# w_down of experts 2 to 30 issued on ScalarE's DMA queue, gate and up alone on the sync queue

### Which function is being tuned?

```python
# D = D_EXPERT = 1024, N_EXPERTS = 32, TOP_K = 4, 256 tokens
logits = h @ w_router + b_router
top_vals, top_idx = lax.top_k(logits, TOP_K)
gates = jax.nn.softmax(top_vals, axis=-1)
# for each expert e, for the tokens that chose it:
gu = xb @ w_gate_up[e] + b_gate_up[e]             # 1024 -> 2048
g = jnp.minimum(gu[:, ::2], SWIGLU_LIMIT)
up = jnp.clip(gu[:, 1::2], -SWIGLU_LIMIT, SWIGLU_LIMIT)
act = g * jax.nn.sigmoid(g * SWIGLU_ALPHA) * (up + 1.0)
y = act @ w_down[e] + b_down[e]                   # 1024 -> 1024, times the gate, added to the token
```

### Which lines change?

ScalarE issues w_down of experts 2 to 30, unit 0 ahead of the copy of y and unit 1 behind it; SyncE issues gate and up. Pairs 1 and 13 (last_but_two) load gate and up for the pair after them in 2 MiB parts where they did so in 4 MiB units. The first half of x comes in two quarters, the second of them behind the first piece of w_in.

```diff
-    BOUND = (E // 2 - 1, E // 2 - 2, E - 1, E // 2)
+    BOUND = (E // 2 - 1, E // 2 - 2, E - 1, E // 2 - 3)
...
-        load_x(0)
+        load_x(0, HALF // 2, x_in[0])
         w_in_v = w_in[0].rearrange("(k p) n -> p k n", p=P)
         for k in range(KD):
             sp.dma_start(w_in_sb[:, k, FW:INW], w_in_v[:, k, FW:INW]).then_inc(win_in[k], 16)
+            if k == 0:
+                load_x(HALF // 2, HALF, x_in_q)
             if k == 2:
-                sp.wait_ge(x_in[0], 16 * NT)
-                load_x(1)
+                sp.wait_ge(x_in_q, 16 * NT)
+                load_x(HALF, D, x_in[1])
...
-        next_dn(0, 1)
-        with sp.Fori(1, MIXED) as g:
+        for p in range(2):
+            next_gu(1, p)
+        with sp.Fori(2, MIXED) as g:
             for p in range(2):
                 next_units(g, p)
-                next_dn(g, p)
         for p in range(2):
-            next_gu(MIXED, p, range(2 - p))
-            next_dn(MIXED, p)
-            next_gu(MIXED, p, range(2 - p, GU_UNITS))
+            next_gu(MIXED, p)
         last_pair = load_count(sp, 0)
         last_but_one = load_count(sp, 1)
-        with sp.Fori(MIXED + 1, last_but_one) as g:
+        last_but_two = load_count(sp, 3)
+        with sp.Fori(MIXED + 1, last_but_two) as g:
             for p in range(2):
-                next_dn(g, p)
                 next_units(g, p)
-        next_dn(last_but_one, 0)
+        for p in range(2):
+            next_gu(last_but_two, p)
         next_gu(last_but_one, 0)
-        next_dn(last_but_one, 1)
         next_gu(last_but_one, 1, range(1))
...
-        def iteration(g, p, last=False):
+        def iteration(g, p, last=False, loads=True):
...
+            if loads:
+                a.wait_ge(dn_used, 2 * DN_UNITS * g + DN_UNITS * p + 1)
+                load_dn(a, (2 * g + (p + 1)) % E, 0)
             a.wait_ge(dn_used, 2 * DN_UNITS * g + DN_UNITS * (p + 1))
             copy(y_sb[:, :], bank[3][:, :]).then_inc(y_copied, 1)
+            if loads:
+                load_dn(a, (2 * g + (p + 1)) % E, 1)
...
         for p in range(2):
-            iteration(0, p)
+            iteration(0, p, loads=p == 1)
...
-        iteration(last_pair, 0)
+        iteration(last_pair, 0, loads=False)
```

More of the change, by code:

```diff
@@ L223, in hybrid_layer @@
     x_in = [sem(f"x_in{h}") for h in range(2)]
+    x_in_q = sem("x_in_q")
     win_in = [sem(f"win_in{k}") for k in range(KD)]
@@ L268, in load_dn @@
         sp.dma_start(dn[u][:, :], w_dn_v[bass.ds(e, 1), u].rearrange("a p n -> (a p) n")).then_inc(dn_in[u], 16)
-    BOUND = (E // 2 - 1, E // 2 - 2, E - 1, E // 2)
-    MOST = (E * PASSES // 2 - 1, E * PASSES // 2 - 2, E * PASSES - 1, E * PASSES // 2)
+    BOUND = (E // 2 - 1, E // 2 - 2, E - 1, E // 2 - 3)
+    MOST = (E * PASSES // 2 - 1, E * PASSES // 2 - 2, E * PASSES - 1, E * PASSES // 2 - 3)
     def load_count(eng, which):
@@ L288, in _, with load_x @@
     def _(sp):
-        def load_x(h):
+        def load_x(lo, hi, done):
             for t in range(NT):
-                sp.dma_start(x_sb[:, t, h * HALF:(h + 1) * HALF], x[0, t * P:(t + 1) * P, h * HALF:(h + 1) * HALF]).then_inc(x_in[h], 16)
-        load_x(0)
+                sp.dma_start(x_sb[:, t, lo:hi], x[0, t * P:(t + 1) * P, lo:hi]).then_inc(done, 16)
+        load_x(0, HALF // 2, x_in[0])
         w_in_v = w_in[0].rearrange("(k p) n -> p k n", p=P)
@@ L346, in next_gu @@
                 load_gu(sp, (2 * g + (p + 2)) % E, k, GU_UNITS * p + k)
[L348 to L352, removed]
         def next_units(g, p):
@@ L507, in _ @@
         a.dma_start(rows2_sb[0:KD // 4, :], norm2.rearrange("l (q n) -> (l q) n", n=4 * P)).then_inc(rows_in, 16)
-        for h in range(2):
-            a.wait_ge(x_in[h], 16 * NT)
+        for part in (x_in[0], x_in_q, x_in[1]):
+            a.wait_ge(part, 16 * NT)
         for t in range(NT):
@@ L866, in _ @@
         step(nc.vector.tensor_reduce(n_max[0:1, 0:1], n_max[0:1, 1:PASSES], AX_X, ALU.add))
-        for n, (per, add) in enumerate(((1, E // 2 - 1), (1, E // 2 - 2), (2, E - 1), (1, E // 2))):
+        for n, (per, add) in enumerate(((1, E // 2 - 1), (1, E // 2 - 2), (2, E - 1), (1, E // 2 - 3))):
             ins = nc.vector.tensor_scalar(trips[0:1, n:n + 1], n_max[0:1, 0:1], float(per), float(add), ALU.mult, ALU.add)
@@ L992, in _ @@
         for k in range(KD):
+            if k + 1 == KD // 4:
+                pe.wait_ge(x_in_q, 16 * NT)
             if k + 1 == KD // 2:
@@ L1407, in _ @@
         pe.wait_ge(gu_row_in, 16)
-        for p in range(2):
-            iteration(1, p, 2)
-        with pe.Fori(2, MIXED + 1) as g:
+        for g in range(1, 3):
+            for p in range(2):
+                iteration(g, p, g + 1)
+        with pe.Fori(3, MIXED + 1) as g:
             for p in range(2):
@@ L1413, in _ @@
         for p in range(2):
-            iteration(MIXED + 1, p, 3)
+            iteration(MIXED + 1, p, 4)
         add_biases()
-        with pe.Fori(MIXED + 2, last_pair) as g:
+        last_but_one = load_count(pe, 1)
+        with pe.Fori(MIXED + 2, last_but_one) as g:
             for p in range(2):
                 iteration(g, p)
-        iteration(last_pair, 0, 4)
-        iteration(last_pair, 1, 4, more=False)
+        for p in range(2):
+            iteration(last_but_one, p, 5)
+        iteration(last_pair, 0, 6)
+        iteration(last_pair, 1, 6, more=False)
         last_scatter(2 * last_pair + 1)
```

### Where does the old version spend its time?

How to read it: one execution, slowest core, us unless ns; L and a number is a source line. 1 busy time by engine, 2 the same in 40 slices (tenths; PEclk the granted TensorE clock), 3 DMA queues, 4 the chain that set the end, 5 groups by cost and what they waited for, 6 DMA issues and landing times.

```text
span 1018.4 us, 12027 instructions
## 1 busy us (share of the span) xinstructions
PE 973.8 (96%) x4612; PEld 414.4 (41%) x4612; DVE 209.5 (21%) x504; ACT 124.4 (12%) x268; POOL 100.6 (10%) x184
## 2 busy tenths in 40 slices
PE   9999999999989898998989899999999999898997
PEld 5755534343434343342434343343434343243432
DVE  1484321111212121101212111101212121011212
ACT  1052010101111111100110111101111101000111
POOL 0100101010101010010101001010101010010000
PEclk9999999999999999999999899999999999999999
DMA  8896999999999999999999999999999999999995
GB/s 305 277 377 261 384 424 404 430 427 431 438 427 430 430 431 429 429 430 436 431 431 432 423 429 422 427 430 432 425 431 434 436 431 426 430 428 431 427 417 241
DMA packets 29462, 417.90 MB, mean 410 GB/s; under 512 B 3339, under 2 KB 5271, under 8 KB 10753
## 3 DMA queue, kind: packets, MB, share of 16 engines
q1 hardware_dynamic: 29104, 417.25, 97.4%
q10 hardware_dynamic: 336, 0.34, 0.1%
HBM read 416.52 MB, written 1.06 MB: 410 GB/s over the span
## 4 chain that ended last, share of the span: by engine, by line
PE 69%; DMA 28%; DVE 1%; SPq 1%; issue 0%; POOL 0%; ACT 0%; DVEq 0%
PE bank L1252 27%; PE bank L1320 18%; DMA dn<-in_w_down_dram 14%; DMA gu_slot<-in_w_gate_up_dram 13%; PE bank L1215 6%; PE bank L1296 4%; PE bank L1307 3%; PE bank L1085 3%; PE bank L1004 1%; PE bank L1267 1%; PE bank L1336 1%; PE bank L1005 1%; PE bank L1028 1%; DMA w_in_sb<-in_w_in_dram 1%; PE bank L1355 1%; PE bank L1192 0%
## 5 line engine op out<-in xcount | busy, mean ns | idle before, releaser
L1252 PE MATMUL bank<-gu_slot,xe 128*64 128x512 f32 x2000 | 441.9, 598 | 13.9 <-DMA gu_slot<-in_w_gate_up_dram 13.9
L1252 PEld LDWEIGHTS bank<-gu_slot,xe 128*64 128x64 f32 x2000 | 151.1, 138 | 297.5 <-issue 282.2
L1320 PE MATMUL bank<-dn,ae 128*64 128x512 f32 x992 | 230.6, 617 | 21.7 <-DMA dn<-in_w_down_dram 21.4
L896 DVE TENSOR_TENSOR guf<-bank,b_gu 128x512 f32<-128x512 f32 x64 | 44.0, 687 | 700.2 <-PE bank L1307 700.2
L1320 PEld LDWEIGHTS bank<-dn,ae 128*64 128x64 f32 x992 | 71.4, 141 | 159.2 <-issue 140.5
L498 ACT ACTIVATE gu_sb<-bank 128x512 f32<-128x512 f32 x64 | 38.2, 597 | 415.3 <-PE bank L1252 402.9
L454 POOL COPY pick_now<-picks 128x4 f32 (+2 forms) x47 | 8.9, 190 | 775.5 <-PE bank L1355 763.1
L1296 PE MATMUL bank<-y_sb,scatter 64*128 64x512 f32 x248 | 70.0, 641 | 0.0
L1215 PEld LDWEIGHTS bank<-hot,x 128*128 128x128 f32 x480 | 54.7, 192 | 11.4 <-issue 11.4
L1215 PE MATMUL bank<-hot,x 128*128 128x128 f32 x480 | 57.6, 278 | 0.0
L1307 PEld LDWEIGHTS bank<-const,gu_sb 128*128 128x128 f32 x256 | 35.8, 209 | 48.6 <-ACT gu_sb L498 24.9
(11 more groups left out here) (161 smaller groups left out, 351.5 us busy)
## 6 DMA issues: line engine op xcount, KB each, us to landing
gu_slot<-in_w_gate_up_dram SPq DMA_DIRECT2D x48, 4096.0 KB, 28.1
dn<-in_w_down_dram SPq DMA_DIRECT2D x61, 2048.0 KB, 18.6
gu_slot<-in_w_gate_up_dram SPq DMA_DIRECT2D x28, 2048.0 KB, 17.6
gu_slot<-in_w_gate_up_dram SPq DMA_DIRECT2D x8, 1024.0 KB, 25.1
w_in_sb<-in_w_in_dram SPq DMA_DIRECT2D x8, 384.0 KB, 7.6
gu_slot<-in_w_down_dram SPq DMA_DIRECT2D x3, 1024.0 KB, 20.1
w_in_sb<-in_w_in_dram SPq DMA_DIRECT2D x8, 256.0 KB, 7.5
w_out_sb<-in_w_out_dram SPq DMA_DIRECT2D x1, 2048.0 KB, 13.3
```

The source lines that it names most:

```text
L896: nc.vector.tensor_tensor(guf[:, :].rearrange("p (j c s) -> p j c s", j=2, c=4), T, bias, ALU.add).then_inc(turned_read, 1)
L1252: ins = mm(bank[n // 2][SLOTS * (n % 2):SLOTS * (n % 2 + 1), :].rearrange("q (m c) -> q m c", c=4), xe[:, 2 * k + r, p, :], by_part[:, r, ...
L1320: ins = mm(bank[3][SLOTS * n:SLOTS * (n + 1), :], ae[:, u, r % 2, r // 2, :], dn[u][:, r * D + n * HALF:r * D + (n + 1) * HALF], start=u = ...
```

### What were the times without the change?

| | |
|---|---|
| median of 3 runs | 1020.24 us (1018.87 to 1021.67) |
| profiled execution, its own time | 1020.42 us |
| its span | 1018.4 us |
| TensorE busy | 973.8 us (96%) |
| ScalarE busy | 124.4 us (12%) |
| HBM read | 416.52 MB |
| share of the chain: TensorE, DMA | 69%, 28% |

### Did it help?

Slower: a run takes 1.5% more time than it did.

The changed kernel takes 1034.16 us (median of 4 runs, 1033.56 to 1037.73) against 1019.56 us before (median of 4, with one run more than the three of the table above). The ratio is 1.0153, 95% interval 1.0136 to 1.0169; the medians alone give 1.0143. It is 14.6 us slower. The profiled execution took 1034.12 us, its span is 1031.9 us.

The account below looks back on a forecast made before the run. The prediction took transfers at 430 GB/s to bound the kernel between 200 and 980 us. Its terms, +6.5 - 3.4 - 0.6, summed to +2.5 us; it forecast 1022 us, range 1012 to 1029.

Parts of the forecast that it names:

- The unchanged rate: Between 200 and 980 us: the change moves the same bytes, so transfers stay at 430 GB/s.
- the strongest rival: Over 780 us of bound stretch, fuller engines lift the rate 1%: 7.8 us back, about 1015 us; faster side's chance 0.33.
- With two queues that share the engines evenly: Late pairs: at 215 GB/s some 2.8 MB of w_down arrives ahead of expert 29's last gate and up piece.
- expert 29's gate and up would set the end, 6.5 us later: Near 937.55 us: that last piece's landing sets the end; w_down arriving ahead of it delays it 6.5 us.
- +2.5 us: Whole kernel: the forecast's net slowdown, +6.5 - 3.4 - 0.6.
- 3.4 us back: At expert 29: 2 MiB parts leave a quarter, not half, of the products behind the last landing, saving 3.4 us.
- 0.6: At the start: the first w_in piece comes 256 KB earlier, saving about 0.6 us.
- ScalarE has room for the issues: ScalarE can take the w_down issues, being busy only 5.91 us in 60.

### Why was the prediction wrong?

It forecast 1022 us, range 1012 to 1029; measured were 1034.16. The side was right, and so was the kind of cause, an order of arrival that suits TensorE less, at an unchanged rate. The order itself and the size were not: w_down came late and gate and up early, where the forecast had it the other way round.

**The unchanged rate: right.** The forecast was that the transfers would stay at 430 GB/s. They did, 430 and 427 GB/s in the two stretches compared. A gain by fuller engines, the strongest rival, did not come.

**"With two queues that share the engines evenly": the step that failed.** The sum had w_down take half of the 430 GB/s and so arrive early, ahead of gate and up. But the two queues got about equal numbers of packets (46 to 43 in 5 us in which both had work), and a packet of gate and up was 32 KB where one of w_down was 16 KB. From 834 to 863 us w_down got 34.8% of the engines' time (294 packets against 284), so that a second unit of w_down, issued at 833.66 us behind the first, landed 29.39 us later. It could be issued only when its buffer was free, and TensorE wanted it some 24.5 us later, for it waited 4.9 us. So w_down was not early at the expense of gate and up, as forecast, but late for their benefit. All of TensorE's waits on loads of expert weights, 45.6 us, were on w_down and none on gate and up. With gate and up in 2 MiB parts, which makes the packets equal, the kernel took 1026.73 us and waited on gate and up; with w_down's packets halved to 8 KB it took 1074.41 us and waited 83.0 us on w_down. At the very end, from 921 to 942 us, where the changed kernel has gate and up in 2 MiB parts, w_down's share was near the even one of the forecast, 47.0%; by then gate and up were already an expert ahead.

**The forecast that expert 29's gate and up would set the end, 6.5 us later: wrong for this kernel.** The last wait on a load was on the second unit of expert 28's w_down; it was 0.5 us and ended at 942.67 us. The last long one, 4.9 us, was on w_down too and ended at 863.05. At 942.67 expert 29's gate and up, 8.4 MB that before were landing just as TensorE wanted them, already lay in SBUF unused. What the transfers bring too early is work that TensorE can't do in time, and it has to do all of it at its own speed behind the last long wait: from 863.20 to 1018 us it was busy for 153.95 of 154.80 us, where before it was busy for 141.77 and still had 7.6 us of waits on loads. Expert 30's gate-up started 13.8 us later than before, and the end came 13.5 us later in the profiles. Where the packets are equal the runs look like the forecast: with gate and up in 2 MiB parts throughout, TensorE's waits are on gate and up (48.0 and 44.4 us in two profiles), and ScalarE's queue still costs 4.1 us by the medians; in a profile of a slower run the last part of expert 29's gate and up came 9.3 us later than in the kernel with the same parts on one queue. The sum put the issue of expert 29's w_down at 924.7 us, where the trace of before has 923.86, which moves its 6.5 us by 0.4 only; and its +2.5 us make 1022.7, not 1022.

**"3.4 us back" for the finer parts at the end, and "0.6" for the earlier w_in: one too large, one of the wrong sign.** With w_down put back on the sync queue and the new start and end kept, the kernel took 1019.06 us, 1.2 us under before. The experts started 1.0 us later, not 0.6 earlier, since the later pieces of w_in are issued behind the landing of the second quarter of x, at 6.65 us, where before the whole first half had landed by 5.38 (waits on w_in 1.6 us where they were 0.5). So the end gave back about 2.2 us, not 3.4; with an interval of 0.2 to 2.3 us on the 1.2, that is known to about 1 us. From the landing of expert 29's last piece to the end it took 78.6 us in that kernel and 80.8 before, 2.2 us less.

**ScalarE has room for the issues: right.** It issued the second unit 0.16 us after TensorE had released it.

The main cause of the measured 14.6 us is the second queue: with w_down back on the sync queue, and nothing else taken back, all of it came back (1019.06 us). At 4 MiB units the second queue cost 15.1 us; with gate and up in 2 MiB parts, where the packets are equal, it cost 4.1 (1026.73 against 1022.6 us). So by the medians some 11 us hang on the unequal packets, and the kernel with w_down's packets halved, at 1074.41 us, bears out the direction. The 11 us are no firm figure: of eight runs with equal packets on two queues five took 1024.5 to 1027.0 us, but three 1031.4 to 1034.3, and why is open. What the remaining 4.1 consist of is argued, not shown: the early w_down delays gate and up, and no run varied that alone.

The Trainium skill, page "DMA: Bandwidth & Descriptors", section "Issuing engines are not separate DMA queues", says that issuing from several engines saves only the issue time, since all run on the same engines and interleave. The unchanged 430 GB/s agree; the 15.1 us show that here the interleaving itself cost time.

### What carries over to other kernels?

When transfers bound a kernel, one queue is a schedule: it delivers in the order in which the program wants the data. A second queue gives that up for shares set by packet sizes, so look at packets and bytes by queue in a stretch where both have work, and do not give the load with the fewest buffers and the nearest use the smaller packets. What the runs here favour is to leave it in the one queue ahead of what can wait; larger packets for it on a second queue were not tried. When the rate is unchanged and the time is not, compare what TensorE waits for last and how much has been delivered by then that it has not used.

### What did the runs show of the hardware that was not expected?

- Between two queues of the same DMA engines the packets came out about equal in number where both had work, though not in size: 46 to 43 in 5 us and 284 to 294 in 29 us at 32 and 16 KB, 85 to 87 in 8 us at 32 and 8 KB (14 of the 172 under 512 B). Other stretches of 6 to 8 us differ, 49 to 103 and 80 to 122 among them. The engines' time went 70 to 33, 66 to 35 and 81 to 18 per cent.
- Loading the same contiguous weights in rows of 16 KB rather than 32 KB, each part issued as its place came free, cost 3.5 us in 1020 on one queue, with a rate of 428 GB/s rather than 429.
